# The meta keys' value product in both attention layers: three products over a padded block, or one over 96 rows

## What was changed

It touches key block 0 alone, in both layers. The 128 partitions of that block's tiles are used in four bands of 32 rows. In the probability rows, ScalarE (`meta_copies`) writes three scaled copies of the 16 meta columns into the second half of the first three 32-column bands, and VectorE's scaling leaves block 0 out; the transpose then has the meta probabilities in every band. `pT_hi` of block 0 is zeroed once, and ScalarE rounds band 2 alone into it; so VectorE's subtraction leaves the whole probability in bands 0 and 1 of `pT_lo` and the low rest in band 2. `value_hi` of block 0 holds the rounded values in bands 0 and 2 and the low rest in band 1. One product over the 96 rows of the first three bands then has all three terms. The first layer's GpSimd no longer makes `value_lo` of block 0, and VectorE makes band 1 in its place.

```diff
             def turn_probs(h, i, groups):
                 n = 8 * h + i
                 pe.wait_ge(probs_ready, n + 1)
-                if n == 0:
-                    pe.wait_ge(zeroed, 1)
...
                     for s, k in enumerate(blocks):
+                        if k == 0:
+                            pe.wait_ge(meta_ready, n + 1)
                         last = pe.transpose(PT[b][:, P * s:P * s + P], rows[n % 3][:, P * k:P * k + P], ident[:, :])
...
-                three_pass(pe, O[:, 0:2 * P], [(value_hi[:, k, cols], value_lo[:, k, cols], pT_hi[:, k, :], pT_lo[:, k, :])
-                                               for k in range(last - 1)], stop=False)
+                pe.matmul(O[:, 0:2 * P], value_hi[THIRDS, 0, cols], pT_lo[THIRDS, 0, :], start=True, stop=False)
+                if j:
+                    three_pass(pe, O[:, 0:2 * P], [(value_hi[:, k, cols], value_lo[:, k, cols], pT_hi[:, k, :], pT_lo[:, k, :])
+                                                   for k in range(1, last - 1)], start=False, stop=False)
...
+                    for part in (QUARTER[0], QUARTER[2]):
+                        act.activation(value_hi[part, 0, :], PJ[b][META_ROWS, 0:2 * DH], ACT.Copy, scale=rms_rows[META_ROWS, 0:1])
+                    act.activation(value_hi[META_ROWS, 0, :], PJ[b][META_ROWS, 0:2 * DH], ACT.Copy, scale=rms_rows[META_ROWS, 0:1]).then_inc(value_rounded, 1)
...
+            def meta_copies(h, i):
+                n = 8 * h + i
+                act.wait_ge(inv_done, n + 1)
+                if n == 0:
+                    act.wait_ge(zeroed, 1)
+                act.activation(meta_columns(rows[n % 3], 0, 3), meta_columns(rows[n % 3], 3, 1).to_broadcast([P, 3, 16]), ACT.Copy,
+                               scale=row_inv[:, n % 4:n % 4 + 1]).then_inc(meta_ready, 1)
...
-                    act.activation(pT_hi[:, k:k + n, P * (i % 2):P * (i % 2) + P],
-                                   PT[b][:, 0:P * n].rearrange("p (a b) -> p a b", b=P), ACT.Copy).then_inc(turn_rounded, 1)
+                    cols, skip = slice(P * (i % 2), P * (i % 2) + P), g == 0
+                    if skip:
+                        act.activation(pT_hi[QUARTER[2], 0, cols], PT[b][QUARTER[2], 0:P], ACT.Copy)
+                    act.activation(pT_hi[:, k + skip:k + n, cols], PT[b][:, P * skip:P * n].rearrange("p (a b) -> p a b", b=P),
+                                   ACT.Copy).then_inc(turn_rounded, 1)
...
                         exp(h, i + 1)
+                        meta_copies(h, i + 1)
                     elif h + 1 < HEADS:
                         exp(h + 1, 0)
                         small_exp(h + 1)
+                        meta_copies(h + 1, 0)
...
-                row = rows[n % 3][:, first:first + used]
+                row = rows[n % 3][:, P:first + used]
                 dve.tensor_scalar(row, row, row_inv[:, n % 4:n % 4 + 1], None, ALU.mult).then_inc(probs_ready, 1)
```

More of the change, by code:

```diff
@@ L67, with meta_columns @@
 TURNS_ALL, TURNS_FIRST, TURNS_LAST = slice(0, 3), slice(0, 2), slice(2, 3)
+META_ROWS, THIRDS = slice(KEY_META - 16, P), slice(0, 96)
+QUARTER = [slice(32 * n, 32 * n + 32) for n in range(4)]
+def meta_columns(row, first, n):
+    return row[:, 32 * first:32 * (first + n)].rearrange("p (a b) -> p a b", b=32)[:, :, 16:32]
 def tile_cols(t):
@@ L336, in fox_layer @@
         turn_full, turn_rounded, turn_split = [sem("turn_full0"), sem("turn_full1")], sem("turn_rounded"), sem("turn_split")
-        scores_full, max_done, exp_done, inv_done, probs_ready = sem("scores_full"), sem("max_done"), sem("exp_done"), sem("inv_done"), sem("probs_ready")
+        scores_full, max_done, exp_done, inv_done, probs_ready, meta_ready = (
+            sem("scores_full"), sem("max_done"), sem("exp_done"), sem("inv_done"), sem("probs_ready"), sem("meta_ready"))
         decay_ready, f_loaded = sem("decay_ready"), [sem("f_loaded0"), sem("f_loaded1")]
@@ L879, in value_block @@
                 act.wait_ge(proj_full[b], nth + 1)
-                act.activation(value_hi[:, t, :], PJ[b][:, 0:2 * DH], ACT.Copy, scale=rms_rows[:, t:t + 1]).then_inc(value_rounded, 1)
+                if t:
+                    act.activation(value_hi[:, t, :], PJ[b][:, 0:2 * DH], ACT.Copy, scale=rms_rows[:, t:t + 1]).then_inc(value_rounded, 1)
+                else:
+                    for part in (QUARTER[0], QUARTER[2]):
+                        act.activation(value_hi[part, 0, :], PJ[b][META_ROWS, 0:2 * DH], ACT.Copy, scale=rms_rows[META_ROWS, 0:1])
+                    act.activation(value_hi[META_ROWS, 0, :], PJ[b][META_ROWS, 0:2 * DH], ACT.Copy, scale=rms_rows[META_ROWS, 0:1]).then_inc(value_rounded, 1)
             def split_keys(h):
@@ L1016, in _ @@
             small_exp(0)
+            meta_copies(0, 0)
             for h in range(HEADS):
@@ L1119, in value_block @@
                 dst = value_32[t % RING] if t else value_first
+                if t == 0:
+                    dve.scalar_tensor_tensor(out=value_hi[QUARTER[1], 0, :], in0=PJ[b][META_ROWS, 0:2 * DH], scalar=rms_rows[META_ROWS, 0:1],
+                                             in1=value_hi[META_ROWS, 0, :].bitcast(F32), op0=ALU.mult, op1=ALU.subtract).then_inc(value_split, 1)
                 if p == 0:
@@ L1416, in low_values @@
                 v = value_order.at[("V", p, t)]
-                pool.wait_ge(value_taken, v + 1)
-                src = value_32[t % RING] if t else value_first
-                pool.tensor_tensor(value_lo[:, t, :], src[:, :], value_hi[:, t, :].bitcast(F32), ALU.subtract).then_inc(value_split, 1)
+                if t:
+                    pool.wait_ge(value_taken, v + 1)
+                    pool.tensor_tensor(value_lo[:, t, :], value_32[t % RING][:, :], value_hi[:, t, :].bitcast(F32), ALU.subtract).then_inc(value_split, 1)
             def split_mix(fb):
@@ L1479, in _ @@
             for n in range(3):
-                last = pool.memset(rows[n][:, 0:KEY_META], 0.0)
-            last.then_inc(zeroed, 1)
+                pool.memset(rows[n][:, 0:KEY_META], 0.0)
+            pool.memset(pT_hi[:, 0, :].bitcast(F32), 0.0).then_inc(zeroed, 1)
             decay(0)
@@ L1671, in latent_attention @@
         turn_rounded = sem("turn_rounded")
-        scores_full, max_done, exp_done, probs_ready, inv_done = sem("scores_full"), sem("max_done"), sem("exp_done"), sem("probs_ready"), sem("inv_done")
+        scores_full, max_done, exp_done, probs_ready, inv_done, meta_ready = (
+            sem("scores_full"), sem("max_done"), sem("exp_done"), sem("probs_ready"), sem("inv_done"), sem("meta_ready"))
         out_full, out_ready, out_stored = sem("out_full"), sem("out_ready"), [sem("out_stored0"), sem("out_stored1")]
@@ L1678, in latent_attention @@
         g_loaded, g_split, pool_step = sem("g_loaded"), sem("g_split"), sem("pool_step")
-        zeroed, mask_ready, small_gated, small_stored = sem("zeroed"), sem("mask_ready"), sem("small_gated"), sem("small_stored")
+        zeroed, bands_zeroed, mask_ready, small_gated, small_stored = sem("zeroed"), sem("bands_zeroed"), sem("mask_ready"), sem("small_gated"), sem("small_stored")
         absorb_loaded, cache_loaded, nat_loaded, uv_loaded = sem("absorb_loaded"), sem("cache_loaded"), sem("nat_loaded"), sem("uv_loaded")
@@ L2521, in turn_probs @@
                 pe.wait_ge(probs_ready, n + 1)
-                if n == 1:
-                    pe.wait_ge(zeroed, 1)
                 for g, blocks in list(enumerate(prob_groups(i)))[groups]:
@@ L2714, in value_block @@
                 act.wait_ge(proj_full[b], nth + 1)
-                act.activation(value_hi[:, t, :], PJ[b][:, 0:2 * DH], ACT.Copy).then_inc(proj_rounded, 1)
+                if t:
+                    act.activation(value_hi[:, t, :], PJ[b][:, 0:2 * DH], ACT.Copy).then_inc(proj_rounded, 1)
+                else:
+                    for part in (QUARTER[0], QUARTER[2]):
+                        act.activation(value_hi[part, 0, :], PJ[b][META_ROWS, 0:2 * DH], ACT.Copy)
+                    act.activation(value_hi[META_ROWS, 0, :], PJ[b][META_ROWS, 0:2 * DH], ACT.Copy).then_inc(proj_rounded, 1)
             def gate_chunk(h, c):
@@ L2733, in exp, with meta_copies @@
                                accum_out=row_sum[:, n % 4:n % 4 + 1]).then_inc(exp_done, 1)
+            def meta_copies(h, i):
+                n = 8 * h + i
+                act.wait_ge(inv_done, n + 1)
+                if n == 1:
+                    act.wait_ge(zeroed, 1)
+                act.activation(meta_columns(probs[n % 2], 0, 3), meta_columns(probs[n % 2], 3, 1).to_broadcast([P, 3, 16]), ACT.Copy,
+                               scale=row_inv[:, n % 4:n % 4 + 1]).then_inc(meta_ready, 1)
             def turn_probs(h, i, groups):
@@ L2739, in turn_probs @@
                     act.wait_ge(turn_full[b], nth + 1)
-                    act.activation(pT_hi[:, k:k + n, P * (i % 2):P * (i % 2) + P],
```

(20 more changed lines are left out.)

## The computation

```python
# first layer, per head and block of 128 queries
logits = einsum('bqhd,bkhd->bhqk', q, k) * A_HEAD_DIM ** -0.5 + decay
p = softmax(where(mask, logits, NEG), axis=-1)
o = einsum('bhqk,bkhd->bqhd', p, v)
x = x + (o * silu(g)) @ a_w_out
...
# second layer
logits = (einsum('bqhn,bkhn->bhqk', q_nope, k_nope) + einsum('bqhr,bkr->bhqk', q_rope, k_rope)) * MLA_SCALE
p = softmax(where(mask, logits, NEG), axis=-1)
o = einsum('bhqk,bkhv->bqhv', p, v)
x = x + (o * silu(gate)) @ b_w_out
```

## Where the time went without the edit

| | |
|---|---|
| timed runs, median (lowest to highest) | 1309.5 us (1309.05 to 1312.43) |
| span of the profiled execution | 1309.3 us |
| TensorE matmul busy (PE) | 1276.4 us, 97%, 8582 instructions |
| VectorE busy (DVE) | 707.1 us, 54%, 1386 instructions |
| ScalarE busy (ACT) | 441.8 us, 34%, 866 instructions |
| GpSimd busy (POOL) | 504.2 us, 39%, 543 instructions |

### Its profile

The page is one execution under the profiler, slowest core; times in us unless marked ns, Lnnn a source line. Parts: engine busy times, 40 slices in busy tenths (PEclk is TensorE's granted clock), DMA queues, the critical chain, the costliest instruction groups (busy, mean ns, idle before and its releaser), DMA issues. The chain is left out here.

```text
span 1309.3 us, 21542 instructions
## 1 busy us (share of the span) xinstructions
PE 1276.4 (97%) x8582; PEld 1239.5 (95%) x8582; DVE 707.1 (54%) x1386; ACT 441.8 (34%) x866; POOL 504.2 (39%) x543
## 2 busy tenths in 40 slices
PE   8999999999999999999999999899999999999997
PEld 8999999999999999989999999789999999998997
DVE  7457463456345443565334388456666666567145
ACT  7324232223222222343114332234443444336211
POOL 0344433525172426153665756412121222137422
PEclk9999999999999999999999999999999999999998
DMA  7231222222131211033423138912212211114412
GB/s 249 70 111 46 80 69 81 74 61 78 53 98 49 86 58 61 26 154 125 169 73 115 53 87 281 279 27 68 59 31 66 76 51 47 51 57 167 166 53 84
DMA packets 55507, 120.66 MB, mean 92 GB/s; under 512 B 12512, under 2 KB 30432, under 8 KB 55152
## 3 DMA queue, kind: packets, MB, share of 16 engines
q1 hardware_dynamic: 52400, 109.88, 25.6%
q0 software_dynamic: 2432, 8.78, 2.5%
q10 hardware_dynamic: 576, 0.63, 0.1%
HBM read 80.57 MB, written 35.89 MB: 89 GB/s over the span
## 5 line engine op out<-in xcount | busy, mean ns | idle before, releaser
L85 PE MATMUL psum<-act,fox_slot_hi 128*128 128x358 f32 (+1 forms) x552 | 183.4, 332 | 2.3 <-DVE act L1057 2.3
L86 PE MATMUL psum<-act,fox_slot_hi 128*128 128x358 f32 (+1 forms) x552 | 180.1, 326 | 0.0
L87 PE MATMUL psum<-act,fox_slot_lo 128*128 128x358 f32 (+1 forms) x552 | 180.0, 326 | 0.0
L1398 POOL TENSOR_SCALAR fox_rows<-fox_f_keys,fox_f_query 128x144 f32<-128x144 f32 (+3 forms) x64 | 51.4, 802 | 185.6 <-PE psum L723 182.4
L85 PEld LDWEIGHTS psum<-act,fox_slot_hi 128*128 128x128 f32 x552 | 104.2, 189 | 3.2 <-issue 3.0
L86 PEld LDWEIGHTS psum<-act,fox_slot_hi 128*128 128x128 f32 x552 | 104.2, 189 | 0.0
L87 PEld LDWEIGHTS psum<-act,fox_slot_lo 128*128 128x128 f32 x552 | 104.1, 189 | 0.0
L912 ACT ACTIVATE fox_rows<-fox_rows,fox_neg_max 128x144 f32<-128x144 f32 (+3 forms) x64 | 50.6, 791 | 103.2 <-DVE fox_neg_max L1147 102.3
L934 ACT ACTIVATE fox_pT_hi<-psum 128x512 fp32r<-128x512 f32 (+3 forms) x112 | 52.3, 504 | 92.9 <-PE psum L723 92.7
L85 PE MATMUL psum<-fox_slot_hi,act 128*128 128x256 f32 (+1 forms) x288 | 81.1, 282 | 0.0
L87 PE MATMUL psum<-fox_slot_hi,act 128*128 128x256 f32 (+1 forms) x288 | 81.0, 281 | 0.0
(11 more groups left out here) (417 smaller groups left out, 3937.2 us busy)
## 6 DMA issues: line engine op xcount, KB each, us to landing
out<-fox_key SPq DMA_DIRECT2D x8, 536.0 KB, 2.7
mix_resid<-in_xT SPq DMA_DIRECT2D x8, 536.0 KB, 3.9
resid_b<-mix_resid SPq DMA_DIRECT2D x8, 536.0 KB, 2.9
q_nope<-mla_nope SPq DMA_DIRECT2D x8, 536.0 KB, 4.9
mla_query<-q_nope SPq DMA_DIRECT2D x8, 536.0 KB, 3.9
mla_end_y<-resid_b SPq DMA_DIRECT2D x8, 536.0 KB, 5.9
fox_f_keys<-f_cum SPq DMA_DIRECT2D x8, 520.0 KB, 4.4
fox_stage<-in_fox_wg SPq DMA_DIRECT2D x8, 512.0 KB, 3.7
```

What stands on the lines that cost most here:

```text
L85: pe.matmul(out, lh, rh, start=start and k == 0, stop=False)
L86: pe.matmul(out, lh, rl, start=False, stop=False)
L87: last = pe.matmul(out, ll, rh, start=False, stop=stop and k == n - 1)
L1398: chain(pool.tensor_scalar(row[:, KEY_META:KEY_META + live], f_keys[h % 2][:, 0:live], 1.0, f_query[:, i + 1, h:h + 1], ALU.mult, ALU.add))
```

## Expected

The prediction took TensorE to bound both attention layers: 15.0 us saved on products less 4 us for added waits gives 11 us off, so 1298.5 us, with a range of 1294 to 1304.5 us.

## On the chip

New time over old: 1.008, so slower.

The change makes the kernel slower: 1321.54 us median (1321.01 to 1324.72) against 1310.97 us for the kernel before on the same chip, a ratio of 1.008 with a 95% interval of 1.0061 to 1.01. The profiled execution spans 1319.6 us.

The account below looks back on a forecast made before the run.

Parts of the forecast that it names:

- TensorE bounds these layers, so what is taken from it comes off nearly whole: Both attention layers: TensorE busy 1276.4 of 1309.3 us with few waits, so an instruction removed shortens the time nearly fully.
- 128 products at 0.117 us, 15.0 us in all: Two of three key block 0 products dropped from each of 64 `values` calls, saving 15.0 us.
- the rounding and the subtraction come 0.6 us later, and that fits: Block 0's rounding and subtraction come some 0.6 us later; this fits in the step shown, not in tight places already waiting.
- The transposes did not wait for the copy: In the step shown, the scaled copy ends near 1006.65, before VectorE's scaling at 1007.03, so transposes do not wait for it.
- Eleven waits of TensorE for low parts grow by 0.3 us each and new ones cost 1 us, 4 us in all: Transposes of the probabilities, both layers: eleven existing waits grow 3 us together, plus 1 us allowed for new ones.
- ScalarE was only 34% busy: The added copy and 32-row rounding per query block, 0.25 to 0.3 us each, lie on ScalarE, which is 34% busy.
- The way to the other side that was named: Delayed roundings hold transposes 0.15 us in each of 128 query steps: 19 us back, 1313.5 us; chance of slower 0.06.

## Looking back

### Why the prediction was wrong

**The main cause.** What ScalarE was given to do delays the roundings and subtractions behind which PSUM banks come free, and TensorE waits there for longer than the 128 products had taken. With these additions put back as they were and the one 96-row product kept, the kernel took 1298.63 us, 0.87% less than before the change; with them it took 1321.54 us. Two additions make most of the difference, and both stand in each of the 128 query steps. One is the extra 32-row rounding: without it alone the kernel took 1310.26 us. The other is a stop: ScalarE must wait for VectorE's reciprocal before it can write the scaled copies, and its next roundings stand behind. Without the stop and the copies the kernel took 1306.20 us; without the stop alone, with the copies unscaled, 1308.95 us. These kernels show times alone, since each leaves out some of the meta keys' share of the result. The intervals of the run without the rounding and of the run without the stop alone overlap, so which of the two costs more is not told.

**TensorE bounds these layers, so what is taken from it comes off nearly whole: right in the main, as long as nothing else is added.** In the run that kept only the product, TensorE was busy 15.7 us less (1260.7 against 1276.4 us), and the time fell by 11.4 us, by its interval 7 to 16 us; TensorE's idle time rose from 32.9 to 36.2 us. That this kernel took 1298.63 us and the prediction was 1298.5 us is chance: the prediction had allowed 4 us for additions that this kernel does not have.

**128 products at 0.117 us, 15.0 us in all: right.** The busy time fell by 15.7 us, and the 96-row product starts 0.12 us ahead of the next, no less and no more than one of 128 rows. The Trainium skill, "TensorE: Matmul & The Clock Gate", section "Back-to-back issue gap", gives N/2.4 + 2.5 ns between the starts of isolated products at full clock, without a term for the rows, and says that a stream of weight loads and products keeps other distances. For 256 columns the formula makes an estimate of 109 ns; the trace's 0.117 to 0.12 us is a little above it.

**In one step that was read, the rounding and the subtraction come 0.6 us later, and that fits: the delay was right, that it fits was wrong.** The step is one of the second layer, with 784 key columns. From the reciprocal to the first subtraction it was 0.74 us (1006.21 to 1006.95) and became 1.36 us. The transposes did not wait for the copy, as predicted, but for the bank. The prediction set the delay against the start of the transposes and left out the subtraction's own 0.69 us: the bank had been free 0.56 us ahead of the transposes' weight load, less than the delay, and the two products fewer brought TensorE 0.23 us forward as well. So the transposes came 0.2 us late even here.

**Eleven waits of TensorE for low parts grow by 0.3 us each and new ones cost 1 us, 4 us in all: this step failed.** The additions cost some 22 us (21.9 us by the ratios). The profiles of the kernel with them and of the kernel without, both with the same 8454 products in the same order, differ by 22.7 us in span. By the distances between starts, 13.5 us of it lie ahead of the transposes, in 56 places and not eleven; 5.0 us ahead of the first product of scores; and 3.4 us ahead of the 96-row product, at the ends of seven heads. As idle time of TensorE 16.2 us show (52.4 against 36.2 us). The other 6.5 us show as busy time (1267.2 against 1260.7 us), and in part they are late starts too: the durations of the records add up to only 2.9 us more (2632.4 against 2629.5 us), and where a product starts late, the record ahead of it overlaps less with it.

The stop, too, was shorter in the step that was read than elsewhere: ScalarE had just read the row sum when the reciprocal came, and sat idle 0.23 us. At the end of a head, VectorE has two subtractions of 1.29 us together to do first, and the stop is 0.55 us. Over the kernel ScalarE sat 58.6 us idle at this stop, 0.46 us in each of 128 steps; here is the second layer's share, from the view of the copy's line in the changed kernel (the operation, then what its engine sat idle for ahead of it, us and times):

```profile
L2782 ACT ACTIVATE mla_probs<-mla_probs,mla_row_inv x64: 333/335/340, 859.2 to 1208.2; 128x48 f32<-128x48 f32 x64
...
  DVE mla_row_inv L2944: 36.4, 64
```

That ScalarE was only 34% busy said nothing about this. Its instructions run in the order of the program, so a wait is handed on to all that stands behind it, also to work that was ready. The rounding of the next head's key was such work: its product was done, and in the kernel with the stop and no copy it waited 0.55 us for a reciprocal that it does not use. The Trainium skill says in the table at the head of "TensorE: Matmul & The Clock Gate" that ScalarE's and VectorE's queues are strictly first in, first out; the traces agree, with these 0.55 us.

**The way to the other side that was named, delayed roundings hold TensorE's transposes for 0.15 us in each of 128 query steps, 1313.5 us: right in kind, too small in all, and given too small a chance.** The transposes lost 13.5 us, 0.11 us a step on average though not in each, and the rest of the 22 us came at products that this rival did not name. Its small chance rested on room that was read in one step, and read too large there.

What stays open: the copy behind the stop adds 7.1 us, the copy without it 1.3 us, but the second copy was also 0.09 us shorter, since it had no scale to read. How much of the difference is the length and how much the place was not taken apart.

### What to carry to other kernels

Before an in-order engine is given an instruction, above all one that waits for another engine, look at what stands behind it in its order, in every kind of step and not in one: the price is the delay of that work, not the engine's busy share. Measure the room from the end of the operation that frees the bank, not from its start, and take off it what the change itself saves on the other engine. Here the stop by itself cost 7.9 us and with the copies behind it 14.9 us, more than the 11.4 us that the product alone gave. The same copies where they wait for no other engine, right behind ScalarE's own exponential and without the scaling, cost 1.3 us for 128 of them, which is not told from nothing.

### What the runs showed of the hardware

ScalarE's time for a copy went by the columns, not by the rows: in the second layer 32 rows of 256 columns took 0.378 us, 128 rows 0.384 us, and a rounding of 32 by 128 took 0.27 us, as one of 128 by 128 did. So each copy or rounding of a 32-row band cost as much as one of all 128 rows.

A scale read from a tile costs ScalarE 0.09 us: the copy of 48 columns took 0.335 us with it and 0.243 us without. The Trainium skill, "ScalarE: Activation LUTs", section "What ACT_TABLE_LOAD costs", gives about 93 ns for each such operand; these runs agree.
